# A two-layer trunk on one core: sigmoids by Ln and Exp on ScalarE in place of VectorE's reciprocal, and a program without loops

## The chip, the cores and the metric

The kernel runs on one core of a Trainium2 chip. Its metric is the device time of one execution in microseconds. The core has five engines with an instruction queue each: TensorE (PE in the profile, its weight loads PEld), VectorE (DVE), ScalarE (ACT), GpSimd (POOL) and SyncE (SP). Transfers between HBM and SBUF are issued by SyncE and GpSimd and carried by 16 DMA engines.

## What is computed

Two layers over 512 tokens of width 1024, float32. Each adds a mixer, an expert FFN and a gated embedding to the stream h:

```python
for i in range(DEPTH):
    h = h + hybrid_mixer(rmsnorm(h, norm_mix_w[i]), w_in[i], conv_w[i], ...)
    h = h + peer_ffn(rmsnorm(h, norm_ffn_w[i]), peer_wq[i], peer_keys[i], peer_u[i], peer_v[i])
    gate = jax.nn.sigmoid(rmsnorm(h, norm_ple_w[i]) @ w_ple_gate[i])
    h = h + gate * (p[i] @ w_ple[i])
return rmsnorm(h, final_norm_w)
# in hybrid_mixer
proj = xn @ w_in
gb, gc, hc, z, xbc, dt = jnp.split(proj, SPLITS, axis=-1)
xbc = jax.nn.silu(causal_dwconv(xbc, mconv_w) + mconv_b)
y_ssd = rmsnorm(y_ssd * jax.nn.silu(z), ssd_norm_w)
```

The sigmoids are those of silu(xbc), silu(z) and the gate. In peer_ffn each token picks 128 of 16384 experts, and each expert is a row of 4 KB of `peer_u` and one of `peer_v`, which have to be fetched by index.

## The kernel before

All five engine programs are written out by hand, with semaphores between them. The tokens are taken in two halves of 256 (two blocks of 128). A *turn* is a half in a layer: turns 0 and 1 are layer 0, turns 2 and 3 layer 1. A turn is `mix`: a norm, the input projection in units of 2 MB of weights (11 units, SP streams them into two buffers `wbuf`), the SSD in four steps, the output projection, the second norm, the queries and the top-k choice of experts. Turns 2 and 3 start with `embed`, the gate of layer 0. After turn 3 comes `last_block` four times, the gate of layer 1 and the final norm. Turns 2 and 3 are one loop (`Fori`) on SP, ScalarE, VectorE and TensorE; GpSimd has one loop over four turns.

The experts' rows of a turn are worked off during the next turn, as background. GpSimd fetches them one at a time (L597, an indirect DMA of 128 rows of 4 KB, 512 KB) into `ring` with 10 slots, and waits for a slot until the row in it was used. A u row is used by one VectorE instruction (L889, a dot product, both operands in SBUF). A v row is used on VectorE (L898, 144 of 256 per turn) or on TensorE (L1334, 112), which needs `diag`, an identity scaled by ScalarE with the row's weights (L628). A table of weights (`embed_stages`, `mix_stages`, `last_stages`) says how many background rows each engine has done before each stage of its foreground; all take them in the same order, inside their own programs. So what stands in a queue ahead of a row holds up the row, and a row that isn't used holds up GpSimd ten rows later.

The input projection of a turn has three *xbc units*, of which TensorE writes one after another to PSUM. For each, ScalarE copies it out (L706), VectorE convolves it (L1033, L1036), ScalarE takes Exp(-x) into the one buffer `etmp` (L710), and VectorE adds one (L950), takes the reciprocal (L952) and multiplies (L954), all by `silu_tail`. Then follow four units of the short convolution (`hc` multiplied in at L1053), and two z units (Exp at L720, `silu_tail` on VectorE). In `embed` and `last_block` the same is done by L963 to L968 and L1264 to L1269. Squares, Ln, Exp and the copies are all ScalarE's; where the next function is in another table set than the loaded one, an ACT_TABLE_LOAD stands ahead of it.

The lines of `silu_tail`, which the change removes:

```python
v.tensor_scalar_add(e, e, 1.0).then_inc(s_vec, own.one())
v.wait_ge(s_vec, own.so_far(turn))
v.reciprocal(e, e).then_inc(s_vec, own.one())
v.wait_ge(s_vec, own.so_far(turn))
v.tensor_tensor(out, e, arg, ALU.mult).then_inc(signal.sem, 1)
```

Of the kernel before, what the change touches and what calls it, by code (L numbers as in the profile page):

```python
# [25 lines left out]
NEG = -3.0e38  # L26
GELU_C = 0.7978845608028654
# [3 lines left out]
VEC_PER_ROUND = 401  # L31
SCA_PER_ROUND = 8


class Signal:
# [7 lines left out]
    def at(self, turn, n):  # L43

        if isinstance(turn, int):
            return min(turn, 2) * self.early + max(turn - 2, 0) * self.per_turn + n + self.head
        return turn * self.per_turn + (2 * self.early - 2 * self.per_turn + n + self.head)


class Steps:  # L50

    def __init__(self, per_round):
        self.n, self.per_round = 0, per_round
# [4 lines left out]

    def so_far(self, turn):
        if isinstance(turn, int):
            return self.n
        return turn * self.per_round + (self.n - 2 * self.per_round)


# [69 lines left out]
def trunk(nc, x, p, norm_mix_w, w_in, conv_w, mconv_w, mconv_b, dt_bias, a_log, d_skip, conv_norm_w,  # L136
# [62 lines left out]
    for q, (gb_, k0, st, n) in enumerate(diag_groups):  # L199
        for j in range(n):  # L200
# [7 lines left out]
    embed_stages = [("e_norm.a", 5), ("e_norm.b", 5), ("e_norm.c", 4), ("e0.0", 4), ("e0.1", 4), ("e1", 5), ("e2.0", 4),  # L208
                    ("e2.1", 4), ("e3", 5), ("e4", 3)]
    mix_stages = [("norm0.a", 5), ("norm0.b", 5), ("norm0.c", 4), ("dt", 4)]  # L210
    mix_stages += [(f"in{u}.{m}", 2) for u in range(U_GB) for m in range(TPU)]
# [19 lines left out]
    with ExitStack() as c:  # L231
# [147 lines left out]
        silu_exp = Signal(sem("s_silu_exp"), XT // TPU)  # L379
        silu_done = Signal(sem("s_silu_done"), XT // TPU)  # L380
        yc_done = Signal(sem("s_yc"), 2)
# [44 lines left out]
        held = sem("s_held")  # L426
        pT_tr = Signal(sem("s_pT_tr"), 1, early=0)
        pT_cp = Signal(sem("s_pT"), 1, early=0)
        pg_exp = Signal(sem("s_ple_exp"), 2, early=0)
        pg_used = Signal(sem("s_ple_exp_used"), 2, early=0)  # L430
# [12 lines left out]
        last_ple, last_used = sem("s_last_ple"), sem("s_last_used")  # L443
        s_fin = sem("s_final")
# [3 lines left out]
        def turn_barrier(eng, turn):  # L448

            eng.drain()  # L450
            eng.sem_inc(turn_end, 1)
            eng.wait_ge(turn_end, (turn + 1) * 4)
            eng.sem_inc(held, 1)
# [22 lines left out]
        def _(sp):  # L476
            def stream(src, par, turn, pos):

                if pos >= 2:

                    sp.wait_ge(proj.sem, proj.at(turn, pos - 1))
                    sp.sem_inc(held, 1)
# [14 lines left out]
            def mix(turn, half, layer, early):  # L497
# [15 lines left out]
                if not early:  # L513

                    sp.wait_ge(xns.sem, xns.at(turn, 2))
                    sp.sem_inc(held, 1)
# [12 lines left out]
                sp.sem_inc(held, 1)  # L529
# [6 lines left out]
                sp.sem_inc(held, 1)  # L536
# [8 lines left out]
            with sp.Fori(0, HALVES) as half:  # L545
# [17 lines left out]
        def _(g):  # L563
# [18 lines left out]
            with g.Fori(0, 2 * HALVES) as bgt:  # L582
                g.wait_ge(handed.sem, handed.at(bgt, 1))
                g.sem_inc(held, 1)
                for i, (who, b, k, slot, nth) in enumerate(rows_of):
                    if who == "u" and b == 1 and k == 0:
                        g.wait_ge(handed.sem, handed.at(bgt, 2))
                        g.sem_inc(held, 1)
# [7 lines left out]
                    g.sem_inc(held, 1)  # L596
# [6 lines left out]
        def _(s):  # L603
            own = Steps(SCA_PER_ROUND)
# [4 lines left out]
            def follow(kind, bgt):  # L609
# [3 lines left out]
                def background(stage):  # L613
                    for who, b, k, slot, nth in entries[done[0]:UPTO[kind][stage]]:
# [3 lines left out]
                        elif who == "tensor" and group_of[b, k][1] == 0:  # L618
# [7 lines left out]
                            s.sem_inc(held, 1)  # L626
# [8 lines left out]
            def norm(turn, half, n, name, background, between=None):  # L635

                for b in range(HB):
# [5 lines left out]
                    else:  # L643
                        m.then_inc(s_sca, own.one())
                        s.wait_ge(s_sca, own.so_far(turn))
                        s.sem_inc(held, 1)
# [3 lines left out]
                s.wait_ge(s_sca, own.so_far(turn))  # L650
# [9 lines left out]
            def embed(turn, half, n0, pos0, background):  # L660

                background("e_norm.a")
                if n0:

                    s.wait_ge(pg_used.sem, pg_used.at(turn, 2 * n0))
                    s.sem_inc(held, 1)
# [3 lines left out]
                for n in range(2):  # L670
# [4 lines left out]
                    else:  # L675
                        s.wait_ge(xnT_done.sem, xnT_done.at(turn, 2 * n0 + 2))
                    s.activation(etmp[:, :, :].rearrange("p a b -> p (a b)"), pp[:, 0].rearrange("p a b -> p (a b)"),
                                 ACT.Exp, scale=-1.0).then_inc(pg_exp.sem, 1)

            def mix(turn, half, early, background):  # L680
# [4 lines left out]
                if not early:  # L685

                    s.wait_ge(pg_used.sem, pg_used.at(turn, 2))
                    s.sem_inc(held, 1)
# [14 lines left out]
                for i in range(XT // TPU):  # L703
# [6 lines left out]
                    s.activation(etmp[:, :, :], xc[:, i * TPU:(i + 1) * TPU, :], ACT.Exp, scale=-1.0).then_inc(silu_exp.sem, 1)  # L710

# [5 lines left out]
                for i in range(2):  # L717
                    background(f"in{U_Z + i}.3")
                    s.wait_ge(proj.sem, proj.at(turn, pos0 + U_Z + i + 1))
                    s.activation(zs[:, i * TPU:(i + 1) * TPU, :], ppt[:, (U_Z + i) % 2], ACT.Exp, scale=-1.0).then_inc(z_exp.sem, 1)  # L720

# [43 lines left out]
                s.wait_ge(s_sca, own.so_far(turn))  # L765
# [5 lines left out]
                s.sem_inc(held, 1)  # L771
# [31 lines left out]
            def last_block(b, background):  # L803
# [20 lines left out]
                for n in range(2):  # L824
                    background(f"last{b}." + "de"[n])
                    s.wait_ge(last_gate, 2 * b + n + 1)
                    if b:
# [3 lines left out]
                                 scale=-1.0).then_inc(last_exp, 1)  # L831
                background(f"last{b}.f")
# [15 lines left out]
            before = own.n  # L848
            with s.Fori(0, HALVES) as half:
# [771 lines left out]
```

## Time and profile before

| | |
|---|---|
| median of three runs | 4153.47 us (4153.26 to 4180.9) |
| the profiled execution | 4193.16 us, span 4191.4 us |
| PE, DVE, ACT, POOL busy | 61%, 71%, 11%, 59% of the span |
| instructions of DVE, ACT, POOL | 5309, 900, 2057 |
| rows by GpSimd (`q0`) | 1073.87 MB, 70.3% of 16 engines' span |
| all other transfers by queue (`q1`) | 191.42 MB, 12.5% |
| RECIPROCAL of 512 columns and more | 24 of 1024 columns, 8 of 512 |
| ACT_TABLE_LOAD | 53, 1283 ns each |

Busy time counts an engine's own work and not its waits. The stages lie in the span as follows: turn 0 to 446 us, then its top-k choice of the second block with the first rows to 654, turn 1 to 1457, turn 2 to 2408, turn 3 to 3363, the last blocks to the end. In the rows below, "idle before" or brackets give how long the engine had waited and what ended it.

### The profile page before, as it was taken

Reading aid. Unit: us, or ns where it says so; the run is one execution under the profiler, and the core shown is the slowest. Engines: PE = TensorE matmul, PEld = TensorE weight load, DVE = VectorE, ACT = ScalarE, POOL = GpSimd, SP = SyncE. Lnnn points to the kernel's source line nnn. Section 1 sums busy time; section 2 is a strip of 40 time slices with the busy share of each in tenths; the row PEclk is TensorE's granted clock in tenths of the full one; section 3 lists DMA queues with packets and bytes.
Section 4 is the critical chain, followed back from the end, with each engine's and each line's share of the span. In section 5 each row is a group of like instructions: output and inputs, shape, how many; then the busy total and the mean of one; then the engine's idle time right before and its main releaser. Section 6 shows DMA issues by size and latency. Waiting matters only on the chain. (4 is left out here: it accounts for less than half of the span.)

```text
span 4191.4 us, 31717 instructions
## 1 busy us (share of the span) xinstructions
PE 2553.4 (61%) x8324; PEld 1533.6 (37%) x8324; DVE 2991.3 (71%) x5309; ACT 455.4 (11%) x900; POOL 2463.9 (59%) x2057
## 2 busy tenths in 40 slices
PE   8877003885688548675678547676678631253486
PEld 7746002663345117542344116553244210011132
DVE  4424787667767888867677888866778878767754
ACT  1011001001111101001111011000111001000011
POOL 0000585446755675667666676666665667777764
PEclk9988556997789868887789968886789965566698
DMA  4311698788998899898998899897898888999995
GB/s 160 133 60 71 224 309 284 282 319 302 323 365 302 292 361 333 326 350 295 344 397 304 290 359 333 329 366 274 315 405 308 327 339 297 339 363 356 368 363 225
DMA packets 392731, 1267.38 MB, mean 302 GB/s; under 512 B 40656, under 2 KB 42080, under 8 KB 392032
## 3 DMA queue, kind: packets, MB, share of 16 engines
q0 software_dynamic: 294912, 1073.87, 70.3%
q1 hardware_dynamic: 97632, 191.42, 12.5%
q8 instruction: 68, 1.11, 0.1%
q14 instruction: 119, 0.97, 0.1%
HBM read 1263.05 MB, written 2.10 MB: 302 GB/s over the span
## 5 line engine op out<-in xcount | busy, mean ns | idle before, releaser
L597 POOL DMA_INDIRECT ring<-in_peer_u_dram,idx_c x1024 | 1306.8, 1276 | 1099.5 <-issue 734.5
L1334 PE MATMUL pv<-ring,diag 128*128 128x512 f32 x1792 | 1062.9, 729 | 882.3 <-DMA ring<-in_peer_v_dram,idx_c 790.8
L597 POOL DMA_INDIRECT ring<-in_peer_v_dram,idx_c x1024 | 1155.8, 1129 | 578.9 <-issue 281.8
L889 DVE SCALAR_TENSOR_TENSOR ring<-ring,xf 128x1024 f32<-128x1024 f32 x1024 | 1224.2, 1223 | 288.4 <-DMA ring<-in_peer_u_dram,idx_c 281.8
L1334 PEld LDWEIGHTS pv<-ring,diag 128*128 128x128 f32 x1792 | 370.3, 223 | 1490.2 <-DMA ring<-in_peer_v_dram,idx_c 828.6
L898 DVE SCALAR_TENSOR_TENSOR h<-ring,gl,h 128x1024 f32<-128x1024 f32 (+1 forms) x576 | 740.3, 1285 | 241.1 <-DMA ring<-in_peer_v_dram,idx_c 214.2
L1403 PE MATMUL pp<-xnT,wbuf 128*128 128x256 f32 x2816 | 641.2, 390 | 61.7 <-DVE arena L1053 43.8
L1403 PEld LDWEIGHTS pp<-xnT,wbuf 128*128 128x128 f32 x2816 | 553.1, 197 | 163.7 <-issue 77.6
L1349 PE MATMUL pp<-ident,arena 128*128 128x128 f32 x160 | 30.0, 366 | 402.4 <-DVE arena L945 402.4
L1495 PE MATMUL pp<-wbuf,arena 128*128 128x512 f32 x512 | 228.2, 604 | 3.9 <-DMA wbuf<-in_w_out_dram 3.9
L1536 PE MATMUL pp<-xnT,wbuf 128*128 128x256 f32 x1024 | 229.2, 380 | 1.1 <-ACT xnT L657 1.1
L628 ACT ACTIVATE diag<-ident,gl 128x128 f32<-128x128 f32 x448 | 141.9, 390 | 657.7 <-PE pv L1334 641.2
L1536 PEld LDWEIGHTS pp<-xnT,wbuf 128*128 128x128 f32 x1024 | 194.6, 191 | 41.3 <-issue 15.2
L1349 PEld LDWEIGHTS pp<-ident,arena 128*128 128x128 f32 x160 | 27.5, 196 | 406.2 <-DVE arena L945 405.1
L1495 PEld LDWEIGHTS pp<-wbuf,arena 128*128 128x128 f32 x512 | 99.4, 195 | 130.4 <-issue 129.7
L1145 DVE SCALAR_TENSOR_TENSOR h<-pp,rstd,h 128x512 f32<-128x512 f32 (+1 forms) x32 | 22.6, 746 | 130.5 <-PE pp L1495 130.5
L1113 DVE TENSOR_TENSOR state<-state,d_chunk 128x512 f32<-128x512 f32 x16 | 11.1, 696 | 146.2 <-PE pp L1474 146.2
L1386 PE MATMUL pp<-wbuf,xnT 128*128 128x512 f32 x128 | 63.0, 655 | 33.6 <-DMA wbuf<-in_w_ple_gate_dram 31.2
L889 DVE DVE_READ_ACCUMULATOR ring<-ring,xf 128x1 f32 x1024 | 82.9, 81 | 0.0
L952 DVE RECIPROCAL etmp<-etmp 128x1024 f32<-128x1024 f32 x12 | 78.6, 6553 | 0.4
L1087 DVE TENSOR_TENSOR arena<-arena,pp 128x1024 f32<-128x1024 f32 x8 | 9.8, 1222 | 80.4 <-PE pp L1403 80.4
L1569 PE MATMUL pp<-wbuf,xnT 128*128 128x512 f32 x128 | 64.1, 663 | 3.5 <-ACT xnT L821 3.5
(215 smaller groups left out, 1963.4 us busy)
## 6 DMA issues: line engine op xcount, KB each, us to landing
wbuf<-in_w_in_dram SPq DMA_DIRECT2D x44, 2048.0 KB, 13.4
wbuf<-in_w_out_dram SPq DMA_DIRECT2D x16, 2048.0 KB, 12.2
wbuf<-in_peer_wq_dram SPq DMA_DIRECT2D x16, 2048.0 KB, 18.5
ring<-in_peer_u_dram,idx_c POOLq DMA_INDIRECT x1024, 6.4
ring<-in_peer_v_dram,idx_c POOLq DMA_INDIRECT x1024, 6.2
wbuf<-in_w_ple_gate_dram SPq DMA_DIRECT2D x6, 2048.0 KB, 24.8
arena<-in_peer_keys_dram SPq DMA_DIRECT2D x4, 1024.0 KB, 7.0
h<-in_x_dram SPq DMA_DIRECT2D x1, 2048.0 KB, 7.7
```

What stands on the lines that cost most here:

```text
L597: g.indirect_dma_start(out=ring[:, slot % RING, :], out_offset=None, in_=u_rows if who == "u" else v_rows, in_offset=bass.IndirectOffsetOn ...
L628: m = s.activation(diag[:, q % 2, j, :], ident[:, :], ACT.Copy, scale=gl[:, b, k0 + st * j:k0 + st * j + 1])
L889: v.scalar_tensor_tensor(out=ring[:, slot % RING, :], in0=ring[:, slot % RING, :], scalar=1.0, in1=xf[:, b, :], op0=ALU.mult, op1=ALU.mult ...
L898: v.scalar_tensor_tensor(out=h_of(bg_half, b), in0=ring[:, slot % RING, :], scalar=gl[:, b, k:k + 1], in1=h_of(bg_half, b), op0=ALU.mult, ...
L952: v.reciprocal(e, e).then_inc(s_vec, own.one())
L1334: mm = t.matmul(pv[:, n * NW:(n + 1) * NW], diag[:, q % 2, j, :], ring[:, slot % RING, n * NW:(n + 1) * NW], start=first, stop=last)
L1349: mm = t.transpose(ppf[:, b * D + k * P:b * D + (k + 1) * P], rows_in[:, b, k * P:(k + 1) * P], ident[:, :])
L1386: mm = t.matmul(pp[:, g, b, :], lhs, wbuf[:, g, k, :], start=(k == 0), stop=(k == nk - 1))
L1403: mm = t.matmul(ppt[:, u % 2, m, :], wbuf[:, u % 2, k, m * P:(m + 1) * P], xnT[:, k, :], start=(k == 0), stop=(k == KT - 1))
L1495: mm = t.matmul(pp[:, (U_OUT + i) % 2, b, :], block_of((yc, ys)[g], k, b), wbuf[:, (U_OUT + i) % 2, k, :], start=(k == 0), stop=(k == KT - 1))
L1536: mm = t.matmul(ppt[:, (U_Q + i) % 2, m, :], wbuf[:, (U_Q + i) % 2, k, m * P:(m + 1) * P], xnT[:, k, :], start=(k == 0), stop=(k == KT - 1))
L1569: mm = t.matmul(ppf[:, n * NW:(n + 1) * NW], xnT[:, k, b % 2 * P:(b % 2 + 1) * P], wbuf[:, n, k, :], start=(k == 0), stop=(k == KT - 1))
```

## The change

`silu_tail` goes. VectorE now computes min(1 + e, 2^63) in one instruction (`denominator`), ScalarE takes Ln of that and then Exp with a scale of −1 (`sigmoid`), and VectorE multiplies. Each sigmoid so has two new hand-overs. In the xbc units the product of a unit is written behind the convolution of the next. In the z units and in `embed` a stage of background rows (`z0s`, `z1s`, weight 2 each; `e1s`, `e3s`, taken out of `e1`, `e3`) stands between denominator and product. ScalarE names one table set at its start, which has Ln and Exp both, and loads no other. All loops are written out, and with them the register arithmetic and the `held` increments between instructions go.

```diff
+            s.preload_act_table_set("natural_log_exp_and_others")
+            def sigmoid(e, signal):
+                s.activation(e, e, ACT.Ln).then_inc(s_sca, own.one())
+                s.wait_ge(s_sca, own.n)
+                s.activation(e, e, ACT.Exp, scale=-1.0).then_inc(signal, 1)
...
                     s.activation(etmp[:, :, :], xc[:, i * TPU:(i + 1) * TPU, :], ACT.Exp, scale=-1.0).then_inc(silu_exp.sem, 1)
+                    s.wait_ge(silu_den.sem, silu_den.at(turn, i + 1))
+                    sigmoid(etmp[:, :, :], silu_sig.sem)
...
+            def denominator(e, signal):
+                v.tensor_scalar(e, e, 1.0, LN_TOP, ALU.add, ALU.min).then_inc(signal, 1)
...
+                def silu(i):
+                    v.wait_ge(silu_sig.sem, silu_sig.at(turn, i + 1))
+                    v.tensor_tensor(xc[:, i * TPU:(i + 1) * TPU, :], etmp[:, :, :], xc[:, i * TPU:(i + 1) * TPU, :],
+                                    ALU.mult).then_inc(silu_done.sem, 1)
...
+                    if i:
+                        silu(i - 1)
                     v.wait_ge(silu_exp.sem, silu_exp.at(turn, i + 1))
-                    silu_tail(turn, xc[:, i * TPU:(i + 1) * TPU, :], etmp[:, :, :], xc[:, i * TPU:(i + 1) * TPU, :], silu_done)
+                    denominator(etmp[:, :, :], silu_den.sem)
+                silu(XT // TPU - 1)
...
-                    silu_tail(turn, zs[:, i * TPU:(i + 1) * TPU, :], zs[:, i * TPU:(i + 1) * TPU, :], ppt[:, (U_Z + i) % 2], z_done)
+                    zt = zs[:, i * TPU:(i + 1) * TPU, :]
+                    denominator(zt, z_den.sem)
+                    background(f"z{i}s")
+                    v.wait_ge(z_sig.sem, z_sig.at(turn, i + 1))
+                    v.tensor_tensor(zt, zt, ppt[:, (U_Z + i) % 2], ALU.mult).then_inc(z_done.sem, 1)
...
-            with g.Fori(0, 2 * HALVES) as bgt:
+            for bgt in range(2 * HALVES):
```

The first place is VectorE at the xbc units of turn 0 (the same in the other turns, with background rows between units). L1033 and L1036 are the convolution, L950, L952 and L954 sum, reciprocal and product. Before:

```order
L1033 TENSOR_SCALAR arena<-arena,paramsT 128x256 x4
L1036 SCALAR_TENSOR_TENSOR arena<-arena,paramsT 128x256 x12
L950 TENSOR_SCALAR etmp<-etmp 128x1024
L952 RECIPROCAL etmp<-etmp 128x1024
L954 TENSOR_TENSOR arena<-etmp,arena 128x1024
```

VectorE at the same place after the change, where L1026 and L1029 are the convolution, L942 the denominator and L1013 the product:

```order
L1026 TENSOR_SCALAR arena<-arena,paramsT 128x256 x4
L1029 SCALAR_TENSOR_TENSOR arena<-arena,paramsT 128x256 x12
L942 TENSOR_SCALAR etmp<-etmp 128x1024
L1026 TENSOR_SCALAR arena<-arena,paramsT 128x256 x4
L1029 SCALAR_TENSOR_TENSOR arena<-arena,paramsT 128x256 x12
L1013 TENSOR_TENSOR arena<-etmp,arena 128x1024
L942 TENSOR_SCALAR etmp<-etmp 128x1024
```

The product of a unit moved behind the next unit's convolution, and the reciprocal has no successor on this engine.

The second place is ScalarE at the xbc units of turn 1. L706 copies a unit out of PSUM, L710 is its Exp, L628 builds the diag for TensorE's background rows. Before:

```order
L706 COPY arena<-pp 128x4x256
L710 ACT_TABLE_LOAD
L710 ACTIVATE etmp<-arena 128x1024
L628 ACTIVATE diag<-ident,gl 128x128 x4
L706 COPY arena<-pp 128x4x256
L710 ACTIVATE etmp<-arena 128x1024
```

After, with L704 the Exp, L598 and L600 Ln and Exp of `sigmoid`, and L623 the diag:

```order
L700 COPY arena<-pp 128x4x256
L704 ACTIVATE etmp<-arena 128x1024
L598 ACTIVATE etmp<-etmp 128x1024
L600 ACTIVATE etmp<-etmp 128x1024
L623 ACTIVATE diag<-ident,gl 128x128 x4
L700 COPY arena<-pp 128x4x256
L704 ACTIVATE etmp<-arena 128x1024
```

The diag and the next unit's copy now stand behind Ln and Exp, which wait for VectorE's denominator; the table load ahead of the Exp is gone.

## Rows read from the trace of the kernel before

The views by line give, for a group of equal instructions, their count, busy us, mean ns of one, and idle us before them with what ended it; those in time give start and us of each.

**Rows 1.** Busy us (instructions) by stage and engine; then PE clock, DMA share, GB/s.

```profile
...
0.00:446.00 446.00, 336.28 (x1533) 271.80 (x1533) 200.69 (x552) 64.35 (x88) 1.23 (x9) 0.89 0.28 100
...
654.00:1457.00 803.00, 567.78 (x1981) 355.99 (x1981) 583.75 (x1080) 97.36 (x202) 464.05 (x397) 0.85 0.86 312
1457.00:2408.00 951.00, 630.53 (x2081) 378.82 (x2081) 741.90 (x1322) 107.58 (x215) 622.28 (x513) 0.82 0.91 333
...
3363.00:4191.00 828.00, 378.32 (x648) 137.74 (x648) 553.40 (x724) 78.47 (x179) 591.59 (x510) 0.70 0.90 335
...
```

**Rows 2.** The same: turn 2's input projection, and 100 us of its query stage.

```profile
...
1592.00:1813.00 221.00, 167.24 (x678) 136.53 (x679) 182.58 (x287) 17.47 (x29) 133.27 (x101) 0.86 0.91 327
2080.00:2180.00 100.00, 77.82 (x266) 48.02 (x265) 75.93 (x126) 14.56 (x23) 66.99 (x62) 0.86 1.03 404
...
```

**Rows 3.** What POOL waits for, whole run: us, times, longest.

```profile
...
POOL ring L597 <- issue: 1016.2, 1843, 445.5
POOL ring L597 <- DVE ring L889: 325.1, 54, 19.4
...
```

**Rows 4.** The same in the last blocks.

```profile
...
POOL ring L597 <- DVE ring L889: 23.0, 7, 7.8
POOL ring L597 <- DVE h L898: 8.1, 1, 8.1
...
```

**Rows 5.** VectorE's reciprocals, by line: count, busy us, mean ns, idle before.

```profile
...
L952 DVE RECIPROCAL etmp<-etmp 128x1024 f32<-128x1024 f32 x12 | 78.6, 6553 | 0.4
...
L952 DVE RECIPROCAL arena<-arena 128x1024 f32<-128x1024 f32 x8 | 52.4, 6553 | 0.3
...
L1266 DVE RECIPROCAL etmp<-etmp 128x512 f32<-128x512 f32 x8 | 26.8, 3353 | 0.3
...
```

**Rows 6.** ScalarE's lines: exponentials and table loads.

```profile
...
L710 ACT ACTIVATE etmp<-arena 128x1024 f32<-128x1024 f32 x12 | 12.7, 1056 | 147.5 <-DVE arena L1036 147.5
...
L830 ACT ACTIVATE etmp<-pp 128x512 f32<-128x512 f32 x8 | 4.8, 597 | 79.0 <-PE pp L1569 79.0
...
L639 ACT ACT_TABLE_LOAD x1 | 1.3, 1283 | 8.6 <-DMA h<-in_x_dram 8.6
...
```

**Rows 7.** VectorE in time, first xbc unit of turn 2: start, duration, instruction, idle before.

```profile
...
1609.11 1.57 DVE L1033 TENSOR_SCALAR arena<-arena,paramsT 128x256 f32<-128x256 f32 x4 [2.48 <-ACT arena L706]
1610.71 5.09 DVE L1036 SCALAR_TENSOR_TENSOR arena<-arena,paramsT 128x256 f32<-128x256 f32 x12
1616.93 0.69 DVE L950 TENSOR_SCALAR etmp<-etmp 128x1024 f32<-128x1024 f32 x1 [1.12 <-ACT etmp L710]
1617.65 6.55 DVE L952 RECIPROCAL etmp<-etmp 128x1024 f32<-128x1024 f32 x1
1624.24 1.23 DVE L954 TENSOR_TENSOR arena<-etmp,arena 128x1024 f32<-128x1024 f32 x1
...
```

**Rows 8.** GpSimd in the same stretch.

```profile
...
1605.45 1.99 POOL L597 DMA_INDIRECT ring<-in_peer_u_dram,idx_c  x1 [0.30 <-issue]
...
1615.26 0.96 POOL L597 DMA_INDIRECT ring<-in_peer_u_dram,idx_c  x1 [0.30 <-issue]
1627.42 1.14 POOL L597 DMA_INDIRECT ring<-in_peer_u_dram,idx_c  x1 [11.19 <-DVE ring L889]
...
```

**Rows 9.** TensorE at the second xbc unit of turn 1.

```profile
...
726.28 3.78 PE L1334 MATMUL pv<-ring,diag 128*128 128x512 f32 x4 [10.00 <-ACT diag L628]
...
```

**Rows 10.** TensorE at the first conv group of turn 2.

```profile
...
1727.98 2.50 PE L1403 MATMUL pp<-xnT,wbuf 128*128 128x256 f32 x5 [21.71 <-DVE arena L1053]
```

**Rows 11.** TensorE at the second z unit of turn 2.

```profile
...
1791.57 3.78 PE L1334 MATMUL pv<-ring,diag 128*128 128x512 f32 x4 [10.34 <-ACT diag L628]
...
```

**Rows 12.** The last block's end, VectorE and ScalarE.

```profile
...
4177.99 3.35 DVE L1266 RECIPROCAL etmp<-etmp 128x512 f32<-128x512 f32 x1
...
4183.78 0.19 ACT L834 ACTIVATION_READ_ACCUMULATOR arena<-h 128x1 f32 x1
4183.99 1.28 ACT L836 ACT_TABLE_LOAD   x1
...
```

More of the change, by code:

```diff
@@ L544, in _ @@
                 turn_barrier(sp, turn)
-            with sp.Fori(0, HALVES) as half:
+            for half in range(HALVES):
                 turn = half + HALVES
@@ L847, in _ @@
             turn_barrier(s, 1)
-            before = own.n
-            with s.Fori(0, HALVES) as half:
+            for half in range(HALVES):
                 turn = half + HALVES
                 s.wait_ge(handed.sem, handed.at(turn - 1, 2))
-                s.sem_inc(held, 1)
                 background = follow("both", turn - 1)
@@ L868, in _ @@
         def _(v):
-            own = Steps(VEC_PER_ROUND)
+            own = Steps()
             def h_of(half, b):
@@ L962, in embed @@
                     v.wait_ge(pg_exp.sem, pg_exp.at(turn, 2 * n0 + n + 1))
-                    v.tensor_scalar_add(e2, e2, 1.0).then_inc(s_vec, own.one())
-                    v.wait_ge(s_vec, own.so_far(turn))
-                    v.reciprocal(e2, e2).then_inc(s_vec, own.one())
-                    v.wait_ge(s_vec, own.so_far(turn))
+                    denominator(e2, pg_den.sem)
+                    background(f"e{2 * n + 1}s")
+                    v.wait_ge(pg_sig.sem, pg_sig.at(turn, 2 * n0 + n + 1))
                     v.wait_ge(proj.sem, proj.at(turn, pos0 + 2 * n + 2))
                     v.tensor_tensor(e2, e2, pp[:, 1].rearrange("p a b -> p (a b)"), ALU.mult).then_inc(s_vec, own.one())
-                    v.wait_ge(s_vec, own.so_far(turn))
+                    v.wait_ge(s_vec, own.n)
                     for b in range(HB):
@@ L1263, in last_block @@
                     v.wait_ge(last_exp, 2 * b + n + 1)
-                    v.tensor_scalar_add(e2, e2, 1.0).then_inc(s_vec, own.one())
-                    v.wait_ge(s_vec, own.n)
-                    v.reciprocal(e2, e2).then_inc(s_vec, own.one())
-                    v.wait_ge(s_vec, own.n)
+                    denominator(e2, last_den)
+                    v.wait_ge(last_sig, 2 * b + n + 1)
                     v.wait_ge(last_ple, b + 1)
@@ L1289, in _ @@
             turn_barrier(v, 1)
-            before = own.n
-            with v.Fori(0, HALVES) as half:
+            for half in range(HALVES):
                 turn = half + HALVES
@@ L1297, in _ @@
                 turn_barrier(v, turn)
-            assert own.n - before == VEC_PER_ROUND, f"vec_turn={own.n - before}"
-            own.n += VEC_PER_ROUND
             turn = 2 * HALVES
@@ L1578, in _ @@
             turn_barrier(t, 1)
-            with t.Fori(0, HALVES) as half:
+            for half in range(HALVES):
                 turn = half + HALVES
```

152 lines of the change are left out of this document (63 added, 89 removed).

## The prediction

> **What bounds the kernel now.** First the table by stage [rows 1]. In turn 0 no gathered rows run and TensorE has the most work (336 of 446 us). From turn 1 on no engine is full: in turn 2 VectorE is busy for 742 of 951 us, GpSimd for 622, TensorE for 631, while the DMA engines stand at 0.91. In the last blocks GpSimd (592 of 828) is ahead of VectorE (553), DMA at 0.90. So a microsecond taken from VectorE is worth up to a microsecond where VectorE ends last, and little where transfers do.
>
> Second, GpSimd's waits [rows 3]. Its largest entry, "issue", is 445.5 us before the first row, and the rest, 570.7 us over 1842 waits, is 0.31 us between two rows. The next one, 325.1 us in 54 waits, is for a ring slot that VectorE has not yet emptied. Third, the place where this happens [rows 7, 8]: VectorE's block for an xbc unit starts at 1609.11 and ends at 1625.47 with conv (1.57 and 5.09), 1.12 idle for the exponential, an add of 0.69, the reciprocal of 6.55 and a product of 1.23, 16.4 us in all. GpSimd issues rows at 0.96 plus 0.30 through the first part, runs out of slots, and then waits 11.19 us. Gathers thus stop for most of the reciprocal.
>
> Fourth, who else waits there. TensorE waited 21.71 us for the VectorE product that follows the xbc units [rows 10], so in turn 2 that stretch is VectorE's. In turn 1 it waited 10.00 us for a diag that ScalarE builds [rows 9], and in the z units of turn 2 10.34 us [rows 11]. Two kinds of places, then: xbc in turns 2 and 3 is limited by VectorE, turn 1 and the z units by a chain over ScalarE.
>
> **The change, part by part.**
>
> *Reciprocals.* Gone are 12 and 8 of 6.55 us and 8 of 3.35 [rows 5], and four of the PLE gate of the same size as the first, 184 us of VectorE. In their place each has a Ln and an Exp on ScalarE. The trace has no Ln of this size; the Exp of the same tile takes 1.06 us (0.60 for 512 columns) [rows 6], and I take it for both. Bounds: 0.60, the smaller tile's, and 2.1, twice it. The denominator is now one instruction with two scalars; before, 0.69 [rows 7]. I keep 0.69; at worst it is a product's 1.23. So 2.1 us of ScalarE plus two hand-overs, for 6.55 of VectorE, and VectorE is free in that time if it has work.
>
> *xbc units.* Work is there: the conv of the next unit. VectorE's part of unit 0 falls to conv, 1.15 and 0.69, 8.5 us; unit 1 has the product of unit 0 too, 9.7; unit 2 two products and an uncovered wait of 2.2 for its sigmoid, about 13. That is 31 instead of 3 times 16.4 = 49, so 17 to 18 us per turn where VectorE sets the end. One buffer holds all three, so the Exp of a unit still waits for the product before it: 1.06 us idle each, as now.
>
> Turns 2 and 3: 17.5 us less VectorE, and TensorE's 21.71 us [rows 10] show that it can follow. The second z unit gains 4.2 (6.55 less 2.2 of ScalarE, which the two background entries of the new stage cover): TensorE's diag [rows 11] stands behind it. The first z unit is worth nothing, VectorE then waits for TensorE's projection. Sum 21.7; I take 20, for the DMA. In the projection (221 us) the engines stand at 0.91 and the best stretch shows 1.03 [rows 2], so the same bytes need at least 195 us: 26 could be saved at most. The gate adds little: its second reciprocal ends where transfers already fill the engines. With a table load or two on the norm, 4. So 24 per turn, 8 to 32.
>
> *Turn 1.* TensorE waits for a diag [rows 9] that stands on ScalarE behind the Exp of the unit, and the change puts a wait for the denominator, Ln and Exp between: 0.75 + 2.1 = 2.9 us later at that place. By the third unit VectorE's saving has passed it, and at the second z unit 4.1 comes back. I take 3 gained, from 15 (if VectorE were the limit) to 6 lost.
>
> *Turn 0.* TensorE is busy without a break through the projection, so the reciprocals there are worth nothing. **Table loads:** 1.28 us each [rows 6]. On the path are those of the two norms: the first one, which came after a wait of 8.6 us for h [rows 6] and now lies ahead of it, and two that stand between a sum of squares and the rows that VectorE scales, 3.7 us; two more before the second norm, 2.4. Sum 6, from 4 to 8. Elsewhere loads lie beside other work of VectorE and TensorE.
>
> *Last blocks.* GpSimd waits for VectorE's foreground in three places, 23.0 and 8.1 us in all, up to 7.8 and 8.1 at a time [rows 4]. Each place has two reciprocals of 3.35, replaced by 1.2 plus hand-overs: 2.1 each, 4.2 a place, 10 to 12 over three. I take 10; nothing if DMA paces, 17 if every wait shrinks to none. At the very end all is serial [rows 12]: after the last Exp 3.35 becomes about 1.25 (2.1), and of four table loads three quarters or all lie on the chain (4.7): 7, from 5 to 8.
>
> *Loops written out.* The register arithmetic and event increments between two rows go. GpSimd's 0.30 us stands before a row in every case [rows 8], whether two or no such instructions lie between, so I cost this at nothing. Were the 0.30 their price, GpSimd would gain up to 0.30 a row. VectorE's u rows follow each other without a gap when data is there.
>
> *Sum.* 6 + 3 + 2 x 24 + 10 + 7 = 74 us from the profiled execution's 4193.2, so 4119. That execution is 1.0% longer than the median; taken off the median 4153.5, scaled alike, it is 73, so 4080. By the ends: 4 − 6 + 16 + 0 + 5 = 19 and 8 + 15 + 64 + 17 + 8 = 112, that is 4134 and 4042.
>
> For a switch of tables the Trainium skill, "ScalarE: Activation LUTs", section "What ACT_TABLE_LOAD costs", states 1.28 us and 1.38 us of drain beside it. The trace shows the load to start 0.02 us after the reduction before it ended [rows 12], so there is no drain to be saved; by the page the end would be worth 5 us more.
>
> **Rivals.**
>
> *Row supply is the limit, not VectorE.* Under a VectorE row a GpSimd issue takes 1.99 us, under conv or reciprocal 0.96 [rows 8]. Each reciprocal gone takes 6.55 us in which GpSimd could make about five rows, and moves them under VectorE's rows at 1.03 us more each: some 5 us back of 6.5. Against it: GpSimd stood idle for 11.19 us of the block, more than is taken away. With DMA at 0.91 it might still come to 7 us in turns 2 and 3 and 3 in the last blocks: 6 + 3 + 14 + 3 + 7 = 33, 4120. The Trainium skill, "SBUF — State Buffer", section "SBUF: two separate sides", speaks for this one: a VectorE operation with two SBUF inputs locks the port pair that it shares with GpSimd. The trace agrees in the two durations.
>
> *ScalarE becomes the chain.* Where ScalarE's queue holds a diag, an Exp of PSUM or a copy behind Ln and Exp, each sigmoid costs 2.9 us: five in turn 1, seven each in turns 2 and 3, so 55, and 8 x 1.6 = 13 in the last blocks; less 13 for turn 0 and the end: +55, 4208. It decides from the point at which TensorE's waits for diag grow by more than VectorE's block shrinks. For it: [rows 9, 11]. Against it: ScalarE is busy for 108 of 951 us [rows 1], and in turns 2 and 3 the xbc units have no diag behind them.
>
> *The loops mattered.* If writing them out takes half of GpSimd's 0.30 us in the stretches that it paces (some 500 rows in the last blocks), about 50 to 75 us come on top: 4020.
>
> That the change doesn't do what it says is excluded: in the program's order only one table load is left, and no reciprocal of 512 columns or more.
>
> **How the numbers follow.** The forecast (VectorE's blocks shrink, the ring refills) 0.61, own range 4050 to 4110; row supply 0.20, 4105 to 4140; loops 0.12, 3990 to 4050; ScalarE 0.07, above 4160. A measurement of this kernel can tell about 1% from no change, that is 4112 to 4195. Faster: 0.58 of the forecast, all of the loops, a fifth of row supply: 0.73. Within 1%: 0.20. Slower: 0.07. The range 4025 to 4132 leaves out about half of the loops' case, ScalarE's and a fourth of row supply: 0.18.
>
> **What would show it.** In turns 2 and 3 GpSimd's waits for VectorE around the xbc units fall from some 11 us to 3 or 4, and TensorE's 21.71 us to under 8; turns 2 and 3 are 20 us and more shorter, turn 0 by 6, turn 1 by about none. GpSimd's gap stays at 0.30. DMA share rises in the projection to 0.95 and over. I am wrong if that share rises without the stretch getting shorter than 212 us (row supply), if TensorE's waits for diag are longer than 13 us (ScalarE), or if the gap is smaller (loops).

## The result and the profile after

The changed kernel takes 4021.05 us (median of four, 4011.23 to 4031.26), before 4156.7 in the same comparison: a ratio of 0.9662, 95% interval 0.9621 to 0.9703. It is faster by 3.4%, where 1.8% was forecast, and lies 4 us below the range. In the profile the span fell from 4191.4 to 4009.5 us.

By stage, the changed kernel (turns 0 to 3, last blocks; columns as in [rows 1]):

```profile
0.00:439.00 439.00, 334.99 (x1533) 270.42 (x1533) 167.78 (x547) 64.55 (x90) 1.23 (x9) 0.88 0.29 101
638.00:1417.00 779.00, 569.82 (x1981) 357.64 (x1981) 550.60 (x1074) 97.30 (x204) 477.30 (x398) 0.86 0.89 321
1417.00:2323.00 906.00, 627.89 (x2081) 380.20 (x2081) 698.30 (x1315) 109.51 (x219) 635.54 (x512) 0.83 0.94 350
2323.00:3228.00 905.00, 632.56 (x2081) 383.08 (x2081) 697.22 (x1315) 109.35 (x219) 630.32 (x512) 0.83 0.94 350
3228.00:4009.00 781.00, 368.82 (x648) 135.16 (x648) 529.15 (x715) 67.80 (x179) 551.51 (x510) 0.74 0.93 355
```

Beside [rows 1], turn 0 is 7 us shorter as forecast, but turn 1 is 24 us shorter (forecast 3), turn 2 is 45 (forecast 24) and turn 3 (before 2408 to 3363) 50. The last blocks are 47 shorter (forecast 17); most of that belongs to the profile of before, as shown below. One profile is one execution: in the changed kernel and four of the kernels below with the same last blocks (no_shift, no_pipe, align_bad, align_good) these took 781 to 794 us, so some 13 us between two profiles of a stage show nothing by themselves.

The main step can be read at the first xbc unit of turn 2. VectorE after, beside [rows 7] (L1026 and L1029 are the convolution, L942 the denominator, L1013 the first unit's product):

```profile
1555.54 1.38 DVE L1026 TENSOR_SCALAR arena<-arena,paramsT 128x256 f32<-128x256 f32 x4
1556.96 5.09 DVE L1029 SCALAR_TENSOR_TENSOR arena<-arena,paramsT 128x256 f32<-128x256 f32 x12
1563.17 0.69 DVE L942 TENSOR_SCALAR etmp<-etmp 128x1024 f32<-128x1024 f32 x1 [1.12 <-ACT etmp L704]
...
1580.54 1.22 DVE L1013 TENSOR_TENSOR arena<-etmp,arena 128x1024 f32<-128x1024 f32 x1
1582.88 0.69 DVE L942 TENSOR_SCALAR etmp<-etmp 128x1024 f32<-128x1024 f32 x1 [1.12 <-ACT etmp L704]
```

The block of the first unit is 8.3 us long instead of 16.4, and the denominator with two scalars costs the 0.69 it was given. GpSimd in the same stretch, beside [rows 8]:

```profile
1561.97 0.94 POOL L586 DMA_INDIRECT ring<-in_peer_u_dram,idx_c  x1 [0.30 <-issue]
1565.27 1.68 POOL L586 DMA_INDIRECT ring<-in_peer_u_dram,idx_c  x1 [2.36 <-DVE ring L884]
```

Its wait for a slot falls from 11.19 to 2.36 us, and the gap between rows stays at 0.30. TensorE at the first conv group of turn 2, where it had waited 21.71 us [rows 10], and at four diags: the second xbc unit of turn 1 [rows 9], the third, the first z unit of turn 2 and, in place of [rows 11], the second:

```profile
1656.63 11.71 PE L1389 MATMUL pp<-xnT,wbuf 128*128 128x256 f32 x53 [0.16 <-DVE arena L1050]
```

```profile
710.09 3.43 PE L1320 MATMUL pv<-ring,diag 128*128 128x512 f32 x4 [12.80 <-ACT diag L623]
...
760.32 3.78 PE L1320 MATMUL pv<-ring,diag 128*128 128x512 f32 x4 [10.57 <-ACT diag L623]
```

```profile
1692.59 5.41 PE L1320 MATMUL pv<-ring,diag 128*128 128x512 f32 x8 [21.88 <-ACT diag L623]
...
1723.06 5.54 PE L1320 MATMUL pv<-ring,diag 128*128 128x512 f32 x8 [7.01 <-ACT diag L623]
```

The wait for VectorE is gone at its place. At the second xbc unit of turn 1 the wait for the diag grew by 2.8 us, as forecast (2.9). But at the first z unit of turn 2, where TensorE had waited for no diag before, it now waits 21.88 us, and 15.79 at the same place in turn 3. ScalarE in that stretch of turn 2:

```profile
1689.22 1.06 ACT L598 ACTIVATE arena<-arena 128x1024 f32<-128x1024 f32 x1 [17.45 <-DVE arena L942]
1690.31 1.06 ACT L600 ACTIVATE arena<-arena 128x1024 f32<-128x1024 f32 x1
1691.28 1.26 ACT L623 ACTIVATE diag<-ident,gl 128x128 f32<-128x128 f32 x4
```

The diag stands behind Ln and Exp of the unit, and these wait 17.45 us for VectorE's denominator. TensorE's wait passes the 13 us that the forecast named as the sign of the ScalarE rival; over the whole run TensorE's waits for diag grew from 76.9 us in 14 to 113.6 in 18. The stretch got shorter all the same. The projection's stretch of turn 2 [rows 2] has become this:

```profile
1540.00:1744.00 204.00, 160.29 (x673) 131.75 (x672) 153.53 (x284) 25.37 (x37) 141.34 (x107) 0.89 0.98 367
```

221 us became 204, and the DMA share 0.98. The end of the changed kernel, beside [rows 12]:

```profile
3999.41 0.60 ACT L827 ACTIVATE etmp<-pp 128x512 f32<-128x512 f32 x1 [4.49 <-PE pp L1555]
4000.03 0.43 DVE L942 TENSOR_SCALAR etmp<-etmp 128x512 f32<-128x512 f32 x1 [3.67 <-ACT etmp L827]
4000.49 0.63 ACT L598 ACTIVATE etmp<-etmp 128x512 f32<-128x512 f32 x1 [0.49 <-DVE etmp L942]
4001.16 0.63 ACT L600 ACTIVATE etmp<-etmp 128x512 f32<-128x512 f32 x1
4001.82 0.69 DVE L1258 TENSOR_TENSOR etmp<-etmp,pp 128x512 f32<-128x512 f32 x1 [1.36 <-ACT etmp L600]
...
4004.64 0.20 ACT L835 ACTIVATE fin<-fin 128x1 f32<-128x1 f32 x1 [0.22 <-DVE fin L1263]
4004.87 0.20 ACT L837 ACTIVATE fin<-fin 128x1 f32<-128x1 f32 x1
```

Ln and Exp take 0.63 each with 0.04 between, and from the denominator's end to the product 1.36 us pass, where the reciprocal took 3.35. These steps at the end went as forecast. What had more effect than forecast had to be found by taking the change apart.

### The profile page after: what moved, and what is told of

It reads as the page before. It is cut to its first block, busy times and chain, and to the rows that moved or that the text cites. A ratio compares the mean times of both kernels' runs of the same rounds, so it can differ in the third digit from the quotient of the medians.

```text
span 4009.5 us, 26062 instructions
## 1 busy us (share of the span) xinstructions
PE 2534.1 (63%) x8324; PEld 1526.5 (38%) x8324; DVE 2814.9 (70%) x5277; ACT 448.8 (11%) x912; POOL 2451.6 (61%) x2057
## 4 chain that ended last, share of the span: by engine, by line
PE 35%; POOL 27%; DVE 14%; DMA 12%; issue 9%; ACT 2%; SPq 0%; POOLq 0%; DVEq 0%; ACTq 0%
POOL ring L586 27%; PE pp L1389 10%; PE pv L1320 8%; DMA ring<-in_peer_v_dram,idx_c 6%; PE pp L1522 6%; PE pp L1481 5%; DVE ring L884 3%; DMA ring<-in_peer_u_dram,idx_c 3%; PE pp L1372 2%; DVE h L892 1%; DVE arena L1029 1%; DMA wbuf<-in_w_out_dram 1%; DMA wbuf<-in_w_ple_gate_dram 1%; DVE arena L1219 1%; DVE arena L1221 1%
## 5 line engine op out<-in xcount | busy, mean ns | idle before, releaser
L586 POOL DMA_INDIRECT ring<-in_peer_u_dram,idx_c x1024 | 1296.3, 1266 | 956.2 <-DVE idx_c L926 437.8
L1320 PE MATMUL pv<-ring,diag 128*128 128x512 f32 x1792 | 1049.9, 722 | 818.8 <-DMA ring<-in_peer_v_dram,idx_c 691.0
L892 DVE SCALAR_TENSOR_TENSOR h<-ring,gl,h 128x1024 f32<-128x1024 f32 x576 | 739.5, 1284 | 217.9 <-DMA ring<-in_peer_v_dram,idx_c 200.5
L623 ACT ACTIVATE diag<-ident,gl 128x128 f32<-128x128 f32 x448 | 141.9, 390 | 623.9 <-PE pv L1320 616.9
L1146 DVE SCALAR_TENSOR_TENSOR h<-pp,rstd,h 128x512 f32<-128x512 f32 x32 | 22.5, 746 | 132.5 <-PE pp L1481 132.5
L1372 PE MATMUL pp<-wbuf,xnT 128*128 128x512 f32 x128 | 63.5, 659 | 33.5 <-DMA wbuf<-in_w_ple_gate_dram 31.3
L1159 DVE MAX8 sv<-arena 128x8 f32<-128x128 f32 x128 | 26.3, 278 | 61.6 <-ACT arena L781 61.6
L634 ACT ACTIVATE etmp<-h 128x1024 f32<-128x1024 f32 x20 | 21.1, 1057 | 384.0 <-DVE h L1146 262.1
## 6 DMA issues: line engine op xcount, KB each, us to landing
wbuf<-in_peer_wq_dram SPq DMA_DIRECT2D x16, 2048.0 KB, 17.7
```

Source lines behind the costliest of these rows:

```text
L586: g.indirect_dma_start(out=ring[:, slot % RING, :], out_offset=None, in_=u_rows if who == "u" else v_rows, in_offset=bass.IndirectOffsetOn ...
L623: m = s.activation(diag[:, q % 2, j, :], ident[:, :], ACT.Copy, scale=gl[:, b, k0 + st * j:k0 + st * j + 1])
L892: v.scalar_tensor_tensor(out=h_of(bg_half, b), in0=ring[:, slot % RING, :], scalar=gl[:, b, k:k + 1], in1=h_of(bg_half, b), op0=ALU.mult, ...
L1320: mm = t.matmul(pv[:, n * NW:(n + 1) * NW], diag[:, q % 2, j, :], ring[:, slot % RING, n * NW:(n + 1) * NW], start=first, stop=last)
L1372: mm = t.matmul(pp[:, g, b, :], lhs, wbuf[:, g, k, :], start=(k == 0), stop=(k == nk - 1))
```

## The experiments

Medians of different comparisons differ by some us for one kernel, so each is given with its ratio to the kernel before, measured beside it.

**The parts of the change.** `form_only` puts back all of the old computation and leaves only the loops written out, without the register arithmetic and the `held` increments:

```diff
-            s.preload_act_table_set("natural_log_exp_and_others")
-                    denominator(etmp[:, :, :], silu_den.sem)
...
+                    silu_tail(turn, xc[:, i * TPU:(i + 1) * TPU, :], etmp[:, :, :], xc[:, i * TPU:(i + 1) * TPU, :], silu_done)
...  (so too for z, the gate and the last blocks; stages and products as before)
```

> The changed kernel with the reciprocals, the table loads, the order of the products and the table of background stages as before; only the loops stay written out. Theory S (sigmoids and tables did it all, the loops nothing, as forecast): about 4150 us, no change from before. Theory L (the written-out program is worth what the forecast lacks, by a quicker restart of GpSimd after a wait for a ring slot: 0.28 instead of 0.81 us after the VectorE row that frees the slot, in some 135 waits): 50 to 75 us less than before, 4080 to 4105, with the latency of the restart at 0.28 and the 0.30 us gap between rows unchanged.

4124.24 us, 0.9934 (0.9902 to 0.9965). So the form brings some 27 us, forecast at nothing.

`form_table` leaves the first line of that diff in, so one table set is used.

> As form_only, but with one table set named at ScalarE's start, so without the 52 table loads after the first. By the forecast's terms (6 us in turn 0, 4.7 at the end, a little at the norms of turns 1 to 3) 12 to 18 us less than form_only. If ScalarE's loads lie on the path at each norm of the other turns too: 25 to 35 us less.

4103.89 us, 0.988 (0.9839 to 0.9921), 20 us less than form_only in the same comparison; expected 12 to 18. The two profiles differ by 28.7 us, 17.7 of them in the last blocks (800.7 and 783.0 us), which is little more than such profiles differ by anyway; so it isn't shown where the loads counted.

`pool_loop_back` and `pool_held` ask whether GpSimd's loop or its increments are what the form brings:

```diff
-            for bgt in range(2 * HALVES):
+            with g.Fori(0, 2 * HALVES) as bgt:      # pool_loop_back only
+                    g.sem_inc(held, 1)              # both, ahead of each row
                     g.indirect_dma_start(
```

> The changed kernel with GpSimd's loop over the four turns as before (waits against a register and an event increment ahead of each row); everything else as changed. Theory L: most of what the written-out form brings is GpSimd's, so it loses 50 to 75 us against the changed kernel, 4070 to 4095. Theory S: no loss, 4020.

> The changed kernel, written out, with only the event increment put back between GpSimd's wait for a slot and the row (so the wait stands in an instruction of its own ahead of the row). If the slow restart comes from the separate instruction: as pool_loop_back, restart at 0.5 to 0.8 us after the row that frees the slot. If it comes from the register: as the changed kernel, restart 0.28 us.

4011.53 us, 0.9664 (0.9628 to 0.97), and 4013.32 us, 0.9664 (0.9628 to 0.97): no loss. Theory L falls, though the restart itself does move: from the end of the last VectorE row to the issue that it lets go, over GpSimd's waits of more than 1 us, the median is 0.27 us in the changed kernel and 0.81 us before, in pool_loop_back and in pool_held. The separate increment makes the restart slow, and that costs nothing here.

`held_dve` puts VectorE's increments back in the changed kernel (`v.sem_inc(held, 1)` ahead of its v rows and in the top-k steps).

> The changed kernel with VectorE's event increments put back ahead of its v rows, its additions and the top-k steps, no loop. If these instructions are what the 26 us between form_only and the kernel before are (576 rows and 88 steps at some 0.05 to 0.15 us, where VectorE is the limit): 10 to 30 us more, 4030 to 4050. If they are hidden, as GpSimd's were: within 8 us, and the 26 us belong to the loop's registers and branches on ScalarE, TensorE, SyncE or VectorE.

4016.82 us, 0.9672 (0.9627 to 0.9716): nothing that can be measured, though the two intervals leave room for some 25 us. No trace shows what one increment costs.

`before_again` is a second profile of the kernel before.

> The kernel before, unchanged, for a second profile. If the 40 us by which the first profiled execution lies above its median sit in the last stretch (third block's norm at 4024 us there), the time between the norms of the second and third last block, 531 us in the first profile, is nearer to the 501 us of form_only; then the written-out form gains nothing there. If it is 525 us or more again, the loop-free form does gain there.

One stretch of 437 us in each, when the third of the last blocks waits while rows are worked off, in the second profile and in the changed kernel's:

```profile
3533.00:3970.00 437.00, 198.04 (x279) 63.70 (x280) 317.53 (x422) 27.54 (x81) 338.95 (x322) 0.68 1.00 385
```

```profile
3405.00:3842.00 437.00, 196.38 (x277) 64.14 (x278) 322.90 (x425) 25.10 (x79) 338.91 (x323) 0.71 1.00 386
```

and the same work in the first profile of before, on which the prediction rests:

```profile
3554.00:4023.00 469.00, 204.71 (x278) 65.68 (x279) 320.31 (x425) 28.09 (x82) 370.88 (x323) 0.66 0.97 360
```

The change did nothing to this stretch, in which the DMA engines stood at 1.00 in two of three, and GpSimd's 592 us of [rows 1] were 32 us too many by that one execution. It also means that the first profile lies above its median for a reason that is no part of the kernel. From the second profile to that of form_only, with VectorE's second copy to `idx_c` in each turn as the mark, turn 1 and the top-k stretch ahead of it gain 1 us and turns 2 and 3 together 14, where VectorE, ScalarE, TensorE and SyncE had their loop; but there the two profiles of before differ by 8 themselves.

`last_recip` puts the reciprocals back in the last blocks of the changed kernel.

> The changed kernel with the reciprocals back in the four last blocks alone. By the forecast (10 us in the middle of the last blocks, 2 at the end): 12 us more than the changed kernel, 4030. If the rows' supply takes the saving back between the blocks, as the profiles of form_table and no_shift suggest (783 us for the last blocks in both): 0 to 4 us more.

4011.37 us, 0.9657 (0.9625 to 0.969): no loss, though by the two intervals 12 us can't be excluded. That the middle of the last blocks gains something which is taken back while the rows are worked off fits this, and isn't shown.

`no_pipe` puts each xbc product directly behind its own sigmoid:

```diff
-                    if i:
-                        silu(i - 1)
                     v.wait_ge(silu_exp.sem, silu_exp.at(turn, i + 1))
                     denominator(etmp[:, :, :], silu_den.sem)
-                silu(XT // TPU - 1)
+                    silu(i)
```

> The changed kernel with each xbc product right behind its own sigmoid, ahead of the next unit's convolution, so VectorE waits 2.2 us more in the first two units. By the forecast's block sum 2 x 2.2 = 4.4 us per turn where VectorE is the limit (turns 2 and 3): 9 us more than the changed kernel; nothing more if the xbc stretch is limited by TensorE or by rows.

4026.44 us, 0.9664 (0.9631 to 0.9697). The 9 us can't be told from nothing; what the forecast lacks doesn't hang on the order of the products.

**The background stages.** `no_shift` gives the new stages no rows:

```diff
-("e1", 3), ("e1s", 2)
+("e1", 5), ("e1s", 0)                           # so too e3, e3s
-            mix_stages += [(f"z{u - U_Z}s", 2)]
+            mix_stages += [(f"z{u - U_Z}s", 0)]
```

> The changed kernel with the weights of the background stages as before: z0s, z1s, e1s and e3s weigh nothing, e1 and e3 five again, so VectorE waits for each z and gate sigmoid with no row in between, and the rows of each later stage are those of before. Theory W (VectorE's freed time alone gave the gain): the waits uncovered, 6 places of 2.2 us in turns 1 to 3 where VectorE is ahead or the work is late anyway, so 0 to 10 us more than the changed kernel. Theory T (the shift of some four rows from the SSD steps to the z stages, and with it where groups of TensorE's rows fall, gave the 13 us that each SSD stretch of turns 1 to 3 became shorter): 25 to 45 us more, with the stretch between the z units and the second norm back at 338 us in turn 2, from 325.

4063.0 us, 0.9767 (0.9727 to 0.9806): 44 us lost by the ratios. The waits laid bare are 2.21 us each at six z and four gate sigmoids of turns 1 to 3, 22 us in all, so cover alone can't be it. The wait for the diag at the first z unit of turn 2 is gone here (the longest for a diag in turn 2 is 4.15 us); nor is it there in the next run, so it took the new stages and the new sigmoids together. `recip_shift` does the converse, the stages of two rows behind each z product in form_table.

> form_table with the z stages of the changed kernel, that is two background rows behind each z product, everything else (reciprocals, order) as in form_table. Theory T: the SSD stretches get shorter by about 13 us per turn in turns 1 to 3, of which some 4 us go into the z stage, so 25 us less than form_table (4104), about 4080. Theory W: as form_table within 10 us.

4078.23 us, 0.9806 (0.9769 to 0.9844), 0.7% or some 30 us less than form_table, with no change to a sigmoid. What VectorE and GpSimd wait for in the SSD steps of turn 2, first no_shift and then the changed kernel (L1460 is TensorE's state product, which VectorE needs at the end of a step):

```profile
DVE state L1114 <- PE pp L1460: 44.4, 4, 15.2
...
POOL ring L586 <- DVE ring L884: 38.5, 7, 12.1
```

```profile
DVE state L1114 <- PE pp L1460: 22.3, 4, 9.4
...
POOL ring L586 <- DVE ring L884: 16.6, 5, 5.7
```

Half of VectorE's wait for TensorE's state product goes, and as much of GpSimd's wait for VectorE; 190 rows are issued from the end of the z units to the second norm in the one, 188 in the other. So it is not the number of rows. One such step of no_shift, first TensorE and then VectorE:

```profile
1856.48 3.78 PE L1320 MATMUL pv<-ring,diag 128*128 128x512 f32 x4 [2.31 <-DMA ring<-in_peer_v_dram,idx_c]
1860.05 3.41 PE L1448 MATMUL pm<-ones,etmp 128*128 128x1 f32 x16
...
1870.51 1.12 PE L1460 MATMUL pp<-arena,b_tok 128*128 128x512 f32 x2
```

```profile
1855.22 1.22 DVE L884 SCALAR_TENSOR_TENSOR ring<-ring,xf 128x1024 f32<-128x1024 f32 x1 [0.46 <-DMA ring<-in_peer_u_dram,idx_c]
...
1871.67 0.69 DVE L1114 TENSOR_TENSOR state<-state,d_chunk 128x512 f32<-128x512 f32 x1 [15.22 <-PE pp L1460]
```

The stage ends with one of TensorE's rows. VectorE is done with its last row at 1856.4 and waits. TensorE has that row only at 1856.48, needs 3.6 us for it, and only then starts the step's own matmuls (L1448 to L1460), for which VectorE waits 15.22 us. No slot of the ring comes free from VectorE meanwhile. If u and v rows of VectorE's stand behind TensorE's last row of the stage, they arrive, and are worked off, while TensorE goes on. By the order of the rows, 1, 1, 1, 0 stood there in the four steps of turn 1 before, and 1, 0, 0, 0 in turns 2 and 3; the shift, by which these steps end two or three rows later, made these 0, 3, 3, 2 and 3, 3, 2, 2. This was an accident of the weights, and can be steered.

`align_bad` and `align_good` move only the ends of four stages, by at most two rows:

```diff
+    for kind in ("mix", "both"):
+        for i in range(4):
+            mid = UPTO[kind][f"ssd{i}c"]
+            UPTO[kind][f"ssd{i}c"] = max(range(mid - 2, mid + 3), key=lambda y: (behind(y), -abs(y - mid)))
```

(`min` and `abs` in align_bad; `behind(y)` counts the rows behind TensorE's last one.)

> The changed kernel with only the ends of the stages ssd0c to ssd3c moved by up to two rows, so that nearly every one ends with a row of TensorE's (0 to 1 rows behind the last of these, where the changed kernel has 0, 3, 3, 2 in turn 1 and 3, 3, 2, 2 in turns 2 and 3). Theory A (TensorE starts a step's foreground only after its last row of the stage has arrived, and VectorE, done with its rows, waits for it; rows behind TensorE's last one hide that wait at 1.7 us each): 26 rows fewer behind, some 35 to 45 us more than the changed kernel, 4055 to 4065, and VectorE's waits for the state product at 8 to 15 us a step instead of 4 to 9. Theory N (it is the number of rows in the SSD steps, not where they end): within 10 us of the changed kernel.

> The same with the ends moved so that as many rows as possible within two stand behind TensorE's last one (3, 5, 5, 4 in turn 1; 3, 3, 3, 4 in turns 2 and 3). Theory A: 5 to 25 us less than the changed kernel, 3993 to 4013. Theory N: no change.

4044.95 us, 0.9717 (0.968 to 0.9754), and 4003.99 us, 0.9628 (0.9591 to 0.9664). The two differ by 41 us with nothing else changed, and their intervals don't meet. Against the changed kernel align_bad lost 24 us, less than expected, and align_good gained 17, neither clear of noise by its interval. align_bad's four ends are as bad as no_shift's, so by the medians 24 of the 44 us hang on them; what the other 20 hang on wasn't taken apart. `lag3` lets TensorE fall behind, at every stage:

```diff
+                def bound(stage):
+                    x = UPTO[kind][stage]
+                    if stage == "end":
+                        return x
+                    y = max(x - 3, done[0])
...
-                    for who, b, k, slot, nth in entries[done[0]:UPTO[kind][stage]]:
+                    upto = bound(stage)
+                    for who, b, k, slot, nth in entries[done[0]:upto]:
```

> The changed kernel with TensorE's background ending three rows ahead of VectorE's at each stage (its rows among the last three are done behind its foreground, not ahead of it). Theory A: the wait for a late row goes at each stage, also at the output projection, where VectorE waits 132 us in all: 20 to 60 us less, 3955 to 4000. Theory N: no change.

> no_shift (background weights as before) with the same lag of TensorE. Theory A: the 45 us that no_shift is longer than the changed kernel go, within 15 us of lag3. Theory N: it stays 35 to 50 us longer than lag3.

3962.05 us, 0.9523 (0.9488 to 0.9557), and 3957.41 us, 0.9516 (0.9481 to 0.9552). Both beat the changed kernel, and the 44 us between shifted and unshifted stages are gone. Theory A is shown, from both sides: the ends of four stages alone give or take 41 us, and where TensorE's last rows of a stage don't stand ahead of its foreground, the shift is worth nothing. VectorE's waits for the state product in turns 1 to 3 go along: 122 us in no_shift, 72 in the changed kernel, 126 in align_bad, 49 in align_good, 34 in lag3.

`form_table_lag3` is form_table with the lag.

> form_table (reciprocals and old order, loops written out, one table set) with TensorE's background ending three rows early, as in no_shift_lag3, which differs from it only by the sigmoids. It gives the sigmoids' own value where the ends of the stages no longer matter. The forecast's terms for them (17.5 + 4.2 in turns 2 and 3, 3 in turn 1, 10 in the last blocks, 2 at the end): 58 us, 4015. As measured from form_table to no_shift: 41 us, 3998. If the lag itself sets free what VectorE is spared: more than 70, above 4027.

4007.19 us, 0.9642 (0.9614 to 0.9669): against no_shift_lag3 the sigmoids are worth 50 us by themselves. With three rows of lag form_table, which still has all its reciprocals, is no slower than the changed kernel.

`no_shift_lag6` has six in place of three.

> no_shift with TensorE six rows behind VectorE at each stage's end in place of three. Theory A by itself: the waits for late rows are gone at three rows where four entries hold one row of TensorE's, but not where eight do, so a little more, 5 to 15 us less than no_shift_lag3 (3957). If the ring's ten slots become the limit (a slot held for six rows longer keeps GpSimd waiting): 5 to 30 us more than no_shift_lag3.

3945.94 us, 0.9501 (0.9465 to 0.9537), the lowest median here, though not clear of no_shift_lag3's. VectorE's waits for the state product in turns 1 to 3 are 0. One of its SSD steps, TensorE and then VectorE:

```profile
1788.64 1.84 PE L1459 MATMUL pm<-ones,etmp 128*128 128x1 f32 x16
...
1795.02 1.12 PE L1471 MATMUL pp<-arena,b_tok 128*128 128x512 f32 x2
...
1795.99 1.88 PE L1331 MATMUL pv<-ring,diag 128*128 128x512 f32 x4
```

```profile
1797.31 1.22 DVE L884 SCALAR_TENSOR_TENSOR ring<-ring,xf 128x1024 f32<-128x1024 f32 x1
...
1798.46 0.69 DVE L1114 TENSOR_TENSOR state<-state,d_chunk 128x512 f32<-128x512 f32 x1
```

The matmuls stand ahead of the late row, and VectorE doesn't wait for them at all.

## Why the prediction was wrong

By ratios, of 4157 us: loops 0.66% (27 us), tables 0.54% (22), sigmoids 1.13% (47), the shift of background rows 1.05% (44). Forecast were 0, 11 to 19, 55 to 63 and 0 (the 4 us per turn for gate and norm loads lie in one or the other). Without the shift's 44 us, or without the loops' 27, the time would have been within the range.

- *The step that failed* is the one on the z units: "which the two background entries of the new stage cover". Entries were counted as cover there and nowhere else, and what they do to the stages behind was put at nothing. They moved the ends of the SSD steps by two or three rows, and with that which engine's row came last ahead of each; that was worth 44 us. No reading of the projection could show it; VectorE's waits for TensorE's state product before (146 us, 117 of them in turns 1 to 3) would have shown that there is something to gain, and the order of rows at the ends of the stages what it hangs on.
- *xbc units*: right in mechanism and size. Forecast 17.5 us and 4.2 at the second z unit, taken as 20; the projection of turn 2 got 17 us shorter, VectorE's first block 8.3 (forecast 8.5), TensorE's 21.71 us went to 0.16. "The first z unit is worth nothing" missed the diag behind it, for which TensorE then waited 21.88 us. The gain in the profile of form_table to no_shift, from the first norm to the last z unit, is 20 us in turn 2 (205 to 185) and 5 in turn 1.
- *Turn 1*: 3 us were forecast, 24 came. By the profiles, with the same mark, the sigmoids brought 10 (802.8 us in form_table, 792.9 in no_shift) and the shift 14 (778.5 in the changed kernel), loops and tables nothing. With TensorE's lag the same two without and with the new sigmoids take 766.5 and 766.9, so the sigmoids' part lies between 0 and 10.
- *Last blocks*: 10 and 2 us were forecast for the sigmoids, and last_recip shows nothing measurable, within some 20 us. The 2 at the end are there, as the lines show; that the supply of rows took back the 10 fits the DMA engines at 1.00 while the rest of the rows is worked off, but isn't shown. The forecast took GpSimd for ahead by the first profile's 592 us, of which 32 were that execution's.
- *Tables*: 22 us by the ratios, 10 to 35 by the scatter of the single times, so against 11 to 19 a miss isn't shown. At the end the loads went as forecast: from the last Exp of a gate to the output's transfer the time went from 11.5 to 7.1 us, of which 2.0 are the reciprocal's and 2.4 two loads. The Trainium skill, "ScalarE: Activation LUTs", section "What ACT_TABLE_LOAD costs", gives each switch 1.38 us of drain beside the load; by an estimate from it these two loads should have brought 2.8 us more. The runs don't agree: 1.2 us came back for each load of 1.28.
- *Loops written out*: "I cost this at nothing" missed 27 us (15 to 41 by the interval). The gap of 0.30 us stayed as said, and GpSimd's loop and increments aren't it; VectorE's increments showed nothing, within some 25 us. The profiles hint at turns 2 and 3, where the other engines had their loop; which of registers, branches or other increments it is wasn't tried and stays open.
- *The rivals*: ScalarE as the chain came in its sign (waits for diag of 21.88 and 15.79 us) and not in its time: these waits grew by 37 us over the run, and the kernel got faster. Row supply didn't hold back the projection: the rows that GpSimd moves under a run of VectorE's u rows still take 1.98 to 1.99 us, and all its u rows took 1266 ns in the mean (1276 before). The rule of the Trainium skill that spoke for it ("SBUF — State Buffer", section "SBUF: two separate sides", the port pair locked by a VectorE operation with two SBUF inputs, there only against a GpSimd operation that reads SBUF, as the reading of `idx_c` would be) agrees with these durations in part only: the convolution L1029 too reads two operands from SBUF, and GpSimd's rows under it, from 1556.73 to 1561.67 us, take 1.00 to 1.01. It decided nothing here, since GpSimd had 11.19 us of idle time to lose. The loops' rival gave nearly the right time (4020) for a reason that the runs refute, so its number is luck.

## What to carry to other kernels

Where engines share background work in one order, look at which engine's item is the last one ahead of each foreground step: the engine that others wait for should stop a few items early, which in this kernel was worth some 99 us with reciprocals (by the ratios of form_table and form_table_lag3) and 104 without (no_shift and no_shift_lag3). A change of weights that only fills a wait moves all later ends, so cost it there too. And profile twice before a stage is called limited by an engine, since one execution was 32 us long in one stretch.

## What was not expected of the hardware

The matmuls of an SSD step (75 in the records) ran at a granted clock of 0.62 in no_shift and of 1.00 in no_shift_lag6, windows of these steps, each behind the 11 us ahead of it:

```profile
1845.00:1856.00 11.00, 3.78 (x4) 1.18 (x4) 6.91 (x10) 0.00 (x0) 8.56 (x9) 0.64 0.89 308
1860.00:1871.50 11.50, 11.50 (x75) 10.57 (x74) 0.00 (x0) 0.00 (x0) 3.75 (x4) 0.62 0.79 298
```

```profile
1777.00:1788.00 11.00, 6.45 (x8) 2.33 (x8) 10.36 (x13) 2.36 (x8) 9.12 (x7) 0.50 0.93 341
1788.60:1796.10 7.50, 7.50 (x75) 6.69 (x74) 3.89 (x6) 0.00 (x0) 5.97 (x6) 1.00 0.94 317
```

1.00 is the upper of the two levels, 2.4 GHz; 0.62 is a mean nearer to the lower, 1.2 GHz: 11.5 us for what takes 7.5. Ahead of it, TensorE was busy for 3.78 of the 11 us from 1845 in no_shift, at a granted clock of 0.64, and for 6.45 of the 11 us from 1777 in no_shift_lag6, at 0.50. So a late row can cost twice, once as a wait and once by the clock of what follows; that the one causes the other was not tried.
